# The last output tiles: norm weights first, then one step with rstd and the input; the last tile by halves

### What is the reference?

```python
def rmsnorm(x, w):
    xf = x.astype(jnp.float32)
    y = xf * lax.rsqrt(jnp.mean(xf * xf, axis=-1, keepdims=True) + EPS)
    return (y * w.astype(jnp.float32)).astype(x.dtype)

def hybrid_layer(x, mem, pre_w, mem_norm_w, w_in, conv_w, pool_w, pool_scale, w_kv, w_out, post_w):
    h = rmsnorm(x, pre_w)
    proj = h @ w_in
    ...
    y = jnp.concatenate([y_conv * jax.nn.silu(gc),
                         y_pool * jax.nn.silu(gp),
                         y_att * jax.nn.silu(ga)], axis=-1) @ w_out
    return x + rmsnorm(y, post_w)
```

### Which lines change?

In the last chunk, tiles 0 to 2 are multiplied by the weights as soon as ScalarE has summed their squares, and then by rstd with the input added in one instruction. The last tile makes all matmuls of its left 512 columns and then those of its right 512; each half has its own sum of squares, the left one entering the logarithm of the whole as a bias; product, last step and store are made by halves. Tile `ss_m`, `ln_m` (used before only for the memory's norm) hold the halves' values.

```diff
+                if s == ("y", nch - 1, 3):
+                    b = plan[s][0] + 1
+                    plan[("y_right",)] = (b, filled[b] + 1, [None], (b, read[b] + 1))
...
+            def last_out_proj():
+
+                b = take(("y", NCH - 1, 3))
+                for half in range(2):
+                    for n, kb in enumerate([3, 4, 5, 6, 7, 0, 1, 2]):
+                        ins = e.matmul(ps[:, b + half, :], lhsT=YT[(NCH - 1) % 2][:, kb, 384:512],
+                                       rhs=w_out_sb[:, kb, half * 512:(half + 1) * 512], start=(n == 0), stop=(n == KB - 1))
+                    ins.then_inc(s_fill[b + half])
...
+            def last_post_norm():
+
+                b = filled(("y", NCH - 1, 3))
+                sumsq(ps[:, b, :], junk[:, 0:512], ss_y[:, 3:4])
+                e.wait_ge(s_sq, nsq[0])
+                e.activation(out=ln_m[:, 0:1], in_=ss_y[:, 3:4], func=AF.Identity, bias=eps_col[:],
+                             scale=1.0 / D).then_inc(s_ln)
+                nln[0] += 1
+                b = filled(("y_right",))
+                sumsq(ps[:, b, :], junk[:, 512:1024], ss_m[:, 0:1])
+                e.wait_ge(s_sq, nsq[0])
+                e.wait_ge(s_ln, nln[0])
+                read_out(("y", NCH - 2, 3))
+                e.activation(out=ln_y[:, 3:4], in_=ss_m[:, 0:1], func=AF.Ln, bias=ln_m[:, 0:1], scale=1.0 / D).then_inc(s_ln)
+                nln[0] += 1
+                e.wait_ge(s_ln, nln[0])
+                e.activation(out=rstd_y[:, 3:4], in_=ln_y[:, 3:4], func=AF.Exp, scale=-0.5).then_inc(s_rsy)
...
-                if c < NCH - 1:
-                    e.wait_ge(s_xr[i], 16 * (c + 1))
-                res = xr if c < NCH - 1 else xin
-                e.tensor_tensor(out=res[i][:], in0=tpost[:], in1=res[i][:], op=ALU.add).then_inc(s_res)
+                e.wait_ge(s_xr[i], 16 * (c + 1))
+                e.tensor_tensor(out=xr[i][:], in0=tpost[:], in1=xr[i][:], op=ALU.add).then_inc(s_res)
+
+            def last_post(i):
+
+                t = 4 * (NCH - 1) + i
+                b = PL[("y", NCH - 1, i)][0]
+                e.wait_ge(s_sq, 4 * NCH + 2 + t + 1)
+                e.wait_ge(s_res, t)
+                if i < 3:
+                    e.tensor_tensor(out=tpost[:].rearrange("p (a f) -> p a f", a=2), in0=ps[:, b:b + 2, :],
+                                    in1=postw_bc[:].rearrange("p (a f) -> p a f", a=2), op=ALU.mult).then_inc(s_read[b])
+                    read_out(("y", NCH - 1, i))
+                    e.wait_ge(s_rsy, t + 1)
+                    e.scalar_tensor_tensor(out=xin[i][:], in0=tpost[:], scalar=rstd_y[:, i:i + 1], in1=xin[i][:],
+                                           op0=ALU.mult, op1=ALU.add).then_inc(s_res)
+                else:
+                    e.tensor_tensor(out=tpost[:, 0:512], in0=ps[:, b, :], in1=postw_bc[:, 0:512], op=ALU.mult).then_inc(s_read[b])
+                    e.wait_ge(s_sq, 4 * NCH + 2 + t + 2)
+                    e.tensor_tensor(out=tpost[:, 512:1024], in0=ps[:, b + 1, :], in1=postw_bc[:, 512:1024],
+                                    op=ALU.mult).then_inc(s_read[b + 1])
+                    read_out(("y", NCH - 1, 3))
+                    e.wait_ge(s_rsy, t + 1)
+                    e.scalar_tensor_tensor(out=xin[3][:, 0:512], in0=tpost[:, 0:512], scalar=rstd_y[:, 3:4],
+                                           in1=xin[3][:, 0:512], op0=ALU.mult, op1=ALU.add).then_inc(s_res)
+                    read_out(("y_right",))
+                    e.scalar_tensor_tensor(out=xin[3][:, 512:1024], in0=tpost[:, 512:1024], scalar=rstd_y[:, 3:4],
+                                           in1=xin[3][:, 512:1024], op0=ALU.mult, op1=ALU.add).then_inc(s_res)
...
-                post(NCH - 1, i)
+                last_post(i)
...
-            store(NCH - 1, 3)
+            for half in range(2):
+                e.wait_ge(s_res, 4 * NCH + half)
+                cols = slice(half * 512, (half + 1) * 512)
+                e.dma_start(out=rows(out_d, 4 * NCH - 1)[:, cols], in_=xin[3][:, cols]).then_inc(s_st[3], 16)
```

More of the change, by code:

```diff
@@ L464, in _ @@
                     attn_out(s[1], s[2])
+                elif s == ("y", NCH - 1, 3):
+                    last_out_proj()
                 elif s[0] == "y":
@@ L708, in _ @@
                 post_norm(c - 1, 3)
-            for i in range(4):
+            for i in range(3):
                 post_norm(NCH - 1, i)
+            last_post_norm()
         @block.vector
@@ L1043, in _ @@
                     store(c - 1, i)
-            store(NCH - 1, 3)
+            for half in range(2):
+                e.wait_ge(s_res, 4 * NCH + half)
+                cols = slice(half * 512, (half + 1) * 512)
+                e.dma_start(out=rows(out_d, 4 * NCH - 1)[:, cols], in_=xin[3][:, cols]).then_inc(s_st[3], 16)
             for i in range(4):
-                e.wait_ge(s_st[i], 16 * NCH)
+                e.wait_ge(s_st[i], 16 * (NCH + i // 3))
     return nc
```

### What did one profiled run look like?

One profiled execution on the slowest core, in us unless ns is written; L12 is line 12 of the kernel. 1 busy time (PEld: TensorE's weight loads), 2 busy tenths in 40 slices (PEclk: granted clock), 3 DMA queues, 4 the chain that ended last, 5 costly groups with the idle time before them and its releaser, 6 DMA issues.

```text
span 509.4 us, 8057 instructions; the slowest of 8 cores (504.3 to 509.4 us)
## 1 busy us (share of the span) xinstructions
PE 470.2 (92%) x2289; PEld 208.5 (41%) x2289; DVE 329.8 (65%) x487; ACT 274.3 (54%) x526; POOL 34.2 (7%) x85
## 2 busy tenths in 40 slices
PE   1779969998759999999999999999999999999993
PEld 1336434533324434443444434443444434443441
DVE  3202895825587817885579638883688648752975
ACT  5335557774635467447564577436654653447252
POOL 5800100100000100010000000010000000000000
PEclk9988999999979999999999999999999999999998
DMA  7999998407515921187116911384118221411124
GB/s 199 155 161 170 268 226 229 147 0 121 211 43 124 251 121 43 68 209 260 44 41 133 314 51 75 97 224 186 42 41 193 98 84 41 137 72 42 42 82 166
DMA packets 45117, 66.37 MB, mean 130 GB/s; under 512 B 27809, under 2 KB 30994, under 8 KB 45074
## 3 DMA queue, kind: packets, MB, share of 16 engines
q1 hardware_dynamic: 39680, 56.93, 36.9%
q0 software_dynamic: 5360, 8.91, 11.7%
q10 hardware_dynamic: 34, 0.01, 0.0%
HBM read 51.68 MB, written 16.78 MB: 134 GB/s over the span
## 4 chain that ended last, share of the span: by engine, by line
PE 82%; DVE 6%; DMA 5%; issue 3%; POOL 2%; ACT 2%; DVEq 0%; ACTq 0%; POOLq 0%
PE ps_all L335 53%; PE ps_all L434 22%; DMA w_in_sb<-w_in 4%; PE ps_all L399 2%; POOL w_in_sb L966 2%; PE ps_all L411 2%; PE ps_all L417 1%; DVE tpost L876 1%; DMA xin<-x 1%; DVE sB L817 1%; ACT xT L521 1%; PE ps_all L344 0%; DVE sA L817 0%; DVE sA L822 0%; DVE sA L813 0%
## 5 line engine op out<-in xcount | busy, mean ns | idle before, releaser
L335 PE MATMUL ps_all<-xT,w_in_sb 128*128 128x512 bf16 x1352 | 305.8, 381 | 5.2 <-DMA w_in_sb<-w_in 2.9
L335 PEld LDWEIGHTS ps_all<-xT,w_in_sb 128*128 128x128 bf16 x1352 | 129.5, 99 | 168.8 <-issue 24.7
L434 PE MATMUL ps_all<-w_out_sb,YT 128*128 128x512 bf16 x512 | 117.2, 384 | 10.1 <-DVE tpost L876 10.1
L876 DVE SCALAR_TENSOR_TENSOR tpost<-ps_all,rstd_y,postw_bc 128x1024 f32<-128x1024 f32 x32 | 41.0, 1282 | 81.7 <-ACT rstd_y L497 81.7
L434 PEld LDWEIGHTS ps_all<-w_out_sb,YT 128*128 128x128 bf16 x512 | 49.8, 99 | 72.8 <-issue 15.9
L489 ACT ACTIVATE junk<-ps_all 128x1024 bf16<-128x1024 f32 x32 | 32.7, 1023 | 76.2 <-PE ps_all L434 76.2
L817 DVE SCALAR_TENSOR_TENSOR sB<-sA,wcol 128x525 f32<-128x525 f32 (+1 forms) x48 | 36.5, 760 | 5.0
L883 DVE TENSOR_TENSOR xr<-tpost,xr 128x1024 f32<-128x1024 f32 x28 | 34.3, 1225 | 5.2 <-DVE tpost L876 5.2
L489 ACT ACTIVATE junk<-xin 128x1024 bf16<-128x1024 f32 x32 | 33.7, 1053 | 4.2 <-DMA xin<-x 3.0
L484 ACT ACTIVATE E<-ps_all 128x512 bf16<-128x512 f32 x64 | 34.7, 608 | 0.4 <-issue 0.2
L484 ACT ACTIVATE sgc<-ps_all 128x512 f32<-128x512 f32 x24 | 14.3, 597 | 29.3 <-PE ps_all L335 29.3
(11 more groups left out here) (85 smaller groups left out, 345.0 us busy)
## 6 DMA issues: line engine op xcount, KB each, us to landing
xin<-x SPq DMA_DIRECT2D x32, 512.0 KB, 9.2
xr<-x SPq DMA_DIRECT2D x28, 512.0 KB, 11.6
out<-xr SPq DMA_DIRECT2D x28, 512.0 KB, 2.6
w_in_sb<-w_in POOLq DMA_DIRECT2D x8, 288.0 KB, 27.4
out<-xin SPq DMA_DIRECT2D x4, 512.0 KB, 2.6
w_in_sb<-w_in POOLq DMA_DIRECT2D x8, 224.0 KB, 11.5
w_in_sb<-w_in POOLq DMA_DIRECT2D x8, 192.0 KB, 20.0
w_out_sb<-w_out POOLq DMA_DIRECT2D x5, 256.0 KB, 61.9
```

Of the source, the lines that this page charges most:

```text
L335: ins = e.matmul(ps[:, b, :], lhsT=weights(name, kb), rhs=xT[c % 2][:, kb, :], start=(kb == 0), stop=(kb == KB - 1))
L434: ins = e.matmul(ps[:, b + half, :], lhsT=YT[c % 2][:, kb, i * 128:(i + 1) * 128], rhs=w_out_sb[:, kb, half * 512:(half + 1) * 512], start ...
L876: e.scalar_tensor_tensor(out=tpost[:].rearrange("p (a f) -> p a f", a=2), in0=ps[:, b:b + 2, :], scalar=rstd_y[:, i:i + 1], in1=postw_bc[: ...
```

### What were the times without the change?

| what | before |
|---|---|
| time, median of 3 runs (lowest to highest) | 560.51 us (510.52 to 563.11) |
| the profiled execution's own time | 510.91 us |
| its span (slowest core; all cores) | 509.4 us (504.3 to 509.4) |
| busy: PE, DVE, ACT | 470.2, 329.8, 274.3 us |
| share of the chain that ended last: PE, DVE, DMA | 82%, 6%, 5% |
| from the last matmul's end (501.37 us) to the end of the span | 8.0 us |

### Faster or slower?

The kernel now needs 0.64% less time.

| what | before | after |
|---|---|---|
| time, median of 8 runs | 511.52 us (510.03 to 563.11) | 508.07 us (506.92 to 565.77) |
| ratio of the times, with its 95% interval | | 0.9936 [0.9917, 0.9955] |
| span of the slowest core in the profiled execution | 509.4 us | 506.7 us |
| mean of the eight cores' spans in it | 506.7 us | 505.1 us |

The ratio is taken over executions in which no die ran at a lower granted clock, which is why it doesn't follow from medians or extremes that hold the executions near 560 us. It says 2.3 to 4.2 us faster, 3.3 us in the middle (0.0064 of 511).

A forecast was written before the change was run, and what follows sets the result against it. TensorE bounds the run to 501.4 us, then VectorE the tail. Last result 1.35 us earlier plus 0.2 to 0.4 of store gives about 1.6: 509.3 from 510.9, 508.9 from 510.5; predicted 509.0 us, range 506.8 to 511.5.

The forecast's parts named there:

- Only the work behind the last matmul can shrink: Whole kernel: TensorE's chain up to 501.4 us stays; only the tail after the last matmul shrinks, about 1.6 us.
- VectorE would be the tighter chain: Tail after the change: VectorE's products and steps, ending near 505.0 us, set the end rather than rstd at about 503.4.
- The last result 1.35 us earlier: End of VectorE's work: two half products of 0.68 and two half steps of 0.75 us end near 505.0.
- rstd at about 503.4 us: Last tile on ScalarE: right half's squares shrink from 1.02 to an estimated 0.6 us, so rstd is there then.
- The store 0.2 to 0.4 us shorter: Last store: it carries 256 instead of 512 KB, estimated to save that much of the landing.
- The feared case: Last tile's stores: halves go one after the other at 2.6 us each, ending 509.9 in place of 509.4; time 511.4.

### Why was the prediction right in kind and short in size?

The forecast was 509.0 us with a range of 506.8 to 511.5, as a gain of 1.6 us (0.3%) behind the last matmul. The time came to 508.07 us and the ratio to 0.9936 [0.9917, 0.9955]. The direction, the place and the time hold; the gain is larger than was summed. The range was wider than the gain, so that the time falls in it says little; the tail, read instruction by instruction, says more.

**The main cause.** The last output tile's work behind TensorE became shorter. Counted from the start of the last 96 matmuls, the last VectorE instruction ends at 24.11 us in place of 25.74 and the span at 26.72 in place of 28.77, on the mean of eight cores: 2.05 us. It takes both parts of the change. With VectorE's new order alone the end came 0.62 us earlier; with the halves in the old order 1.02; with both 2.05. In the old order VectorE waits for rstd and then has the whole product and the addition ahead of it, 2.79 us from rstd to the last result; with both parts only a remainder of the right product and two half steps stand behind rstd, 1.76 us.

**Only the work behind the last matmul can shrink.** Right, as far as the runs can tell. The last 96 matmuls take 20.7 us before and after, and what lies ahead of them agrees within 0.4 us (last paragraph of this part). With only the last tile's matmuls reordered the tail stayed at 28.78 us and the ratio at 1.0004 [0.9982, 1.0025].

**VectorE would be the tighter chain.** Right, and the trace shows it: rstd is ready 0.35 us before the half step that uses it starts, because VectorE is still at the right product. The margin is small: an estimated 0.25 us, as a step that only waits for rstd starts about 0.1 us after it in the kernel with the halves in the old order.

**The last result 1.35 us earlier.** It is 1.63, and this is the step that was mis-sized. The four half instructions, of 0.68, 0.68, 0.75 and 0.75 us, were laid end to end, 3.1 us from the third tile's last step to the end with the rounding. Measured they start 0.61, 0.60 and 0.65 us apart and the fourth takes 0.75: 2.61 us, and 2.72 with the gap ahead of them. None of the four needs the one just ahead of it, and each starts before that one's recorded end; a gap stands only where an instruction waits for the one ahead (0.17 us between the third tile's product and its step, 0.11 before the left product, which overwrites what that step reads). That is 0.4 us; some of it is lost again because the third tile's last step ended 0.14 us later than was forecast, counted from the same start.

**rstd at about 503.4 us.** The prediction counted from squares at 501.80 us, 0.4 us behind the last matmul, kept that delay, and let the squares shrink from 1.02 to 0.6 us. From rstd's end before, 503.59, these terms give 503.17; 503.4 fits the start of the VectorE step behind it (503.77 less 0.42). On the same clock rstd came at 503.0, 0.60 us earlier than before. Of that 0.28 is a pause of ScalarE ahead of the last tile's squares, which the forecast did not know of: with one small ScalarE instruction put there, and nothing else changed, squares and last result both came 0.28 us earlier. In the changed kernel the pause stands before the left half's squares, while TensorE still multiplies, and none before the right half's. The shorter squares gave the other 0.32: from their start to rstd 1.48 us pass in place of 1.80, as three waits in place of one stand ahead of the logarithm (0.20 us idle in place of 0.09). As VectorE sets the end, that rstd came before the forecast did not move the last result.

**The store 0.2 to 0.4 us shorter.** This was an estimate without a row behind it. It is 0.42: the span ends 2.61 us behind the last result in place of 3.03. With the changed kernel's last tile stored in one piece it was 3.05. The feared case, two half stores of 2.6 us one after the other and a time of 511.4, did not occur: the left half goes out at 503.68 us, while VectorE makes the right one, and each lands in 2.0 to 2.5 us, depending on the core.

**The rest of the timed gain.** The first comparison gave 3.3 us and a second one, with more executions of the kernel before, 2.8 (ratio 0.9945 [0.9926, 0.9963]); the tail gives 2.05 to 2.15. What is left over lies in what differs between cores and executions before the chunks in the middle, where the weights and inputs are loaded: in the profiled execution of the kernel before, the first output tile's squares start at 115.9 to 120.8 us by core and the last 96 matmuls at 475.5 to 480.6, while a chunk in the middle lasts 55.77 us on the cores of both kernels. The time is that of the slowest core. In the second comparison the mean of the cores' spans fell by 2.40 us (506.46 to 504.06); the slowest core stood 2.11 us above that mean before and 1.68 after, each with a standard error of 0.15 to 0.2, and that difference, not clear of noise, makes up the rest of the 2.8. On the mean of the cores, spans less the tail were 477.55 and 477.69 us for the kernel before, 477.78 and 477.34 for the changed one in two comparisons, and 477.2 to 477.5 for four variants: none shows the 1.2 us that an effect ahead of the tail would need. A few tenths of a microsecond there are not excluded.

### What carries over to other kernels?

Behind the last matmul, put in front of the late scalar whatever doesn't need it, and split that work until it fits before the scalar is ready: here neither the order (0.62 us) nor the split (1.02 us) gave what both gave together (2.05 us). Add up independent instructions of one engine by their distance from start to start, not by their recorded lengths plus gaps. Count a small gain at the end from a start that both kernels share, core by core: it was read to some hundredths of a microsecond there, while the times of the slowest core could not tell 2 us from 3 with certainty.

### What did the runs show of the hardware?

- ScalarE paused for 0.28 us, between two waits that were both satisfied, at a fixed place in its stream: before its 1212th record (waits included) on all cores of six of the seven kernels traced, with like pauses before the 700th and the 828th, 128 and 384 records from one another. In the seventh, one small instruction more put the place under a wait for TensorE and the pause no longer cost anything. What causes it wasn't settled.
- Independent VectorE instructions on 128x512 f32, recorded as 0.68 to 0.75 us long, started 0.60 to 0.67 us apart; one that waits for the one ahead started 0.10 to 0.17 us after its recorded end.
- Two stores of 256 KB, issued 0.66 us apart, landed in 2.0 to 2.5 us each, against 2.6 to 2.9 for one of 512 KB at the same place. In the two profiles of the changed kernel the span ended either 2.4 to 2.5 or 2.7 to 2.9 us behind the last result, depending on the core; which core gets which wasn't explained.
